# Giving each block's activation rows their own distance from the weights in SBUF

## The edit

The rows of each block start at a place of their own, in elements of 4 bytes: five starts in `xq`, five in `ffn`, whose low part begins 32 elements later than the high part as before. With the allocated sizes the weights then lie 48, 144, 176, 240 and 112 bytes behind the normalised rows of the five blocks, and 208, 160, 224, 48 and 112 bytes behind the hidden rows, modulo 256. The sizes of the rows, the weights and the instructions are the same.

```diff
-XROW_AT = 48
-HIDDEN_AT = (0, 32)
+XROW_AT = (52, 28, 20, 4, 36)
+HIDDEN_AT = (28, 40, 24, 4, 52)
+LOW_HIDDEN = 32
...
-    x_rows = (rows_at(xq["h"], XROW_AT, C), rows_at(xq["l"], XROW_AT, C), Q)
-    xs = [(xh, xl, B) if n == 2 * DEPTH else x_rows for n in range(NORMS)]
-    hid_rows = (rows_at(ffn["hh"], HIDDEN_AT[0], FC), rows_at(ffn["hl"], HIDDEN_AT[1], FC))
+    x_rows = [(rows_at(xq["h"], at, C), rows_at(xq["l"], at, C), Q) for at in XROW_AT]
+    xs = [(xh, xl, B) if n == 2 * DEPTH else x_rows[n // 2] for n in range(2 * DEPTH + 2)]
+    hid_rows = [(rows_at(ffn["hh"], at, FC), rows_at(ffn["hl"], at + LOW_HIDDEN, FC)) for at in HIDDEN_AT]
...
-            product(f"down{layer}", *hid_rows, Q, (hid_lo, FC * layer))
+            product(f"down{layer}", *hid_rows[layer], Q, (hid_lo, FC * layer))
...
-        product("down4", *hid_rows, Q, (hid_lo, FC * DEPTH))
+        product("down4", *hid_rows[DEPTH], Q, (hid_lo, FC * DEPTH))
...
-                    nc.scalar.copy(hid_rows[0][:, s + 2 * i, w], hid[:, s, w]).then_inc(hid_hi, 1)
+                    nc.scalar.copy(hid_rows[ffn_index][0][:, s + 2 * i, w], hid[:, s, w]).then_inc(hid_hi, 1)
...
-                V.tensor_tensor(hid_rows[1][:, s + 2 * i, w], hid[:, s, w],
-                                hid_rows[0][:, s + 2 * i, w].bitcast(F32), ALU.subtract).then_inc(hid_lo, 1)
+                V.tensor_tensor(hid_rows[index][1][:, s + 2 * i, w], hid[:, s, w],
+                                hid_rows[index][0][:, s + 2 * i, w].bitcast(F32), ALU.subtract).then_inc(hid_lo, 1)
```

## The computation

```python
for i in range(4):                          # first_block
    h = rmsnorm(x, norm_mix_g[i])
    x = x + mixer_i(h, ...)                 # h @ w_in is its first product
    x = x + swiglu(rmsnorm(x, norm_ffn_g[i]), f_w13[i], f_w2[i])
# second_block: one layer of the same kind, over 272 positions
h = h + _mixer(_rmsnorm(h, norm_mix_w[l]), w_in[l], ...)
h = h + _swiglu(_rmsnorm(h, norm_ffn_w[l]), w_ffn_gate[l], w_ffn_up[l], w_ffn_down[l])

def _swiglu(u, w_gate, w_up, w_down):
    return (jax.nn.silu(u @ w_gate) * (u @ w_up)) @ w_down     # 1024 -> 2 x 2816 -> 1024
```

## Baseline

| | |
|---|---|
| median time | 1778.13 us (two runs, 1777.78 and 1778.49) |
| time of the profiled execution | 1759.64 us |
| its span | 1757.8 us |
| mean granted TensorE clock | 0.988 |
| TensorE matmul, busy | 1698.9 us (97%), 13,776 matmuls |
| weight load | 1605.3 us (91%) |
| VectorE | 1227.2 us (70%) |
| ScalarE | 970.2 us (55%) |
| DMA | 290.15 MB, mean 165 GB/s |

### Profiler output for the unedited kernel

The page is one execution under the profiler, slowest core; times in us unless marked ns, Lnnn a source line. Parts: engine busy times, 40 slices in busy tenths (PEclk is TensorE's granted clock), DMA queues, the critical chain, the costliest instruction groups (busy, mean ns, idle before and its releaser), DMA issues.

```text
span 1757.8 us, 37337 instructions
## 1 busy us (share of the span) xinstructions
PE 1698.9 (97%) x13776; PEld 1605.3 (91%) x13776; DVE 1227.2 (70%) x2013; ACT 970.2 (55%) x1352; POOL 12.8 (1%) x20
## 2 busy tenths in 40 slices
PE   7999999998999999999999999999999999999997
PEld 7999999888999987569999999999999877799997
DVE  6887766586776587888776688776566665577764
ACT  4468744365775444207774445775454644468742
POOL 0000200000000000000000000000000000000000
PEclk9999999999999999999999999999999999999998
DMA  6567664533867554105666455667464431256662
GB/s 201 169 196 246 194 222 140 165 109 97 250 199 224 166 160 143 60 1 170 201 200 215 153 173 178 206 191 243 150 191 132 142 134 61 72 162 198 194 224 71
DMA packets 79545, 290.15 MB, mean 165 GB/s; under 512 B 9739, under 2 KB 12140, under 8 KB 79340
## 3 DMA queue, kind: packets, MB, share of 16 engines
q1 hardware_dynamic: 79468, 289.11, 52.6%
HBM read 288.03 MB, written 1.05 MB: 164 GB/s over the span
## 4 chain that ended last, share of the span: by engine, by line
PE 82%; DVE 12%; ACT 2%; issue 2%; DVEq 1%; DMA 0%; SPq 0%; ACTq 0%
PE bank L570 24%; PE bank L572 23%; PE bank L571 23%; DVE wlo L1516 3%; PE bank L858 2%; PE bank L845 1%; DVE rinv L1522 1%; DVE conv_cv L1625 1%; PE bank L799 1%; PE bank L954 1%; ACT whi L1148 1%; PE bank L1050 1%; DVE hy_z L1765 1%; PE bank L1023 1%; PE bank L1060 1%
## 5 line engine op out<-in xcount | busy, mean ns | idle before, releaser
L1148 ACT CAST whi<-raw 128x1024 fp32r<-128x1024 f32 (+1 forms) x490 | 538.5, 1100 | 332.8 <-PE bank L572 290.6
L570 PE MATMUL bank<-xq_h,whi 128*128 128x256 f32 x2384 | 667.1, 280 | 8.7 <-DVE wlo L1516 8.6
L572 PE MATMUL bank<-xq_h,wlo 128*128 128x256 f32 x2384 | 660.5, 277 | 0.0
L571 PE MATMUL bank<-xq_l,whi 128*128 128x256 f32 x2384 | 660.5, 277 | 0.0
L1516 DVE TENSOR_TENSOR wlo<-raw,whi 128x1024 fp32r<-128x1024 f32 (+1 forms) x491 | 629.1, 1281 | 5.3 <-ACT whi L1148 2.7
L570 PEld LDWEIGHTS bank<-xq_h,whi 128*128 128x128 f32 x2384 | 448.0, 188 | 19.8 <-DVE wlo L1516 13.1
L571 PEld LDWEIGHTS bank<-xq_l,whi 128*128 128x128 f32 x2384 | 448.2, 188 | 1.5 <-issue 1.5
L572 PEld LDWEIGHTS bank<-xq_h,wlo 128*128 128x128 f32 x2384 | 448.6, 188 | 0.0
L570 PE MATMUL bank<-ffn_hh,whi 128*128 128x256 f32 x880 | 242.9, 276 | 0.0
L571 PE MATMUL bank<-ffn_hl,whi 128*128 128x256 f32 x880 | 242.9, 276 | 0.0
L572 PE MATMUL bank<-ffn_hh,wlo 128*128 128x256 f32 x880 | 242.9, 276 | 0.0
(11 more groups left out here) (336 smaller groups left out, 2375.6 us busy)
## 6 DMA issues: line engine op xcount, KB each, us to landing
raw<-in_w SPq DMA_DIRECT2D x414, 512.0 KB, 3.6
raw<-in_w SPq DMA_DIRECT2D x80, 704.0 KB, 4.2
att_bias<-in_bias SPq DMA_DIRECT2D x4, 512.0 KB, 6.0
hy_w<-in_filt_w SPq DMA_DIRECT2D x8, 256.0 KB, 5.0
hy_decay<-in_decay SPq DMA_DIRECT2D x4, 512.0 KB, 4.3
mla_uq<-in_uq SPq DMA_DIRECT2D x1, 1152.0 KB, 5.2
x<-in_xT SPq DMA_DIRECT2D x1, 1024.0 KB, 5.9
out<-x SPq DMA_DIRECT2D x8, 128.0 KB, 2.0
```

The lines of the kernel that those rows point to most:

```text
L570: pe.matmul(ps, whi[:, slot, wc], hi[:, k, cols], start=first, stop=False)
L571: pe.matmul(ps, whi[:, slot, wc], lo[:, k, cols], start=False, stop=False)
L572: mm = pe.matmul(ps, wlo[:, slot, wc], hi[:, k, cols], start=False, stop=last)
L1148: nc.scalar.copy(slices(whi, p % RING, k, to), raw_slices(p % RING, k, to)).then_inc(panel_hi, 1)
```

## A guess before measuring

TensorE was taken to bound the kernel, busy for 97% of the span. The time before, 1778 us, plus 11 us for a quarter of the moved matmuls slowing gave 1789 us, range 1752 to 1840.

## On the chip

Run time went up by 1.7%.

The changed kernel took 1792.72 us (median of two executions, 1787.99 and 1797.45) against 1778.13 us. The quotient of these two medians is 1.0082, while the ratio on record is 1.0168, with an interval of 1.0095 to 1.0242; it cannot be worked out from the two executions of the kernel before that are listed. So the changed kernel is slower by about 1 to 2%. Ratios are taken over executions, without those over 1.5% above the fastest of their kernel, so they differ a little from the quotients of the medians.

What follows compares the result with a forecast made beforehand.

Steps and rivals of the forecast that it cites:

- The kernel is bound by TensorE's pace, and nothing else is moved: Whole kernel: TensorE busy 97% of the span; no instruction, byte or wait changes; ScalarE and VectorE write costs vanish behind products.
- The pace is not fixed: First product stretch, same distance: a matmul every 116.7 ns instead of 112, so an unlucky distance may add some 4 ns.
- the 112 and 116.7 ns: Start-to-start times from matmuls counted in 30 us: 267 in dense stretches, 257 in the first product stretch.
- A mixture: Moved matmuls: some distances harmless, some costly, nothing gained; a quarter of 10,224 lose 4.3 ns, 11 us.
- the term: The 11 us added for a quarter of the 10,224 moved matmuls losing 4.3 ns each.
- 1778 + 11 = 1789 us: Whole kernel: the time before plus the loss of a quarter of the moved matmuls; 0.50 for within 2%.
- The other side: Half the moved matmuls reach 107 ns, saving 29 us, for 1749 us; chance 0.15 for faster by over 2%.

Runs made afterwards that it cites:

- second comparison: The changed kernel again, unedited, timed in rounds beside the kernel before: 1788.19 us against 1765.33 us, ratio 1.014, interval 1.0072 to 1.0208.

## Looking back

### Why the prediction was right in its time and wrong in its sum

The changed kernel is slower by 1 to 2%. The main cause: at most of the new distances (from the rows' start to that of the weights, modulo 256 bytes), TensorE starts a matmul every 116.5 to 120.1 ns in the dense products of the feed-forward parts, where the distance of 64 bytes allows 113.3. In the traces the ten feed-forward stretches, an up and a down product in each block, grew from 905.6 to 944.0 us, by 38.4, and the spans by 37.9. That distance is what counts was shown by moving one operand at a time. With only the rows moved, to a distance of 224 bytes everywhere, the third block's down product took 61.5 us instead of 59.8; with only the weights moved to the same distance, 61.6; with both moved together and the distance kept at 64, 59.8, and the kernel's time had a ratio of 1.0001. All ten stretches were slow in each of the first two kernels, two of ten in the third. With all rows at 144 every down product took 59.8 to 59.9 us and the kernel 1753.51 us, 0.9928 of before.

Point by point:

- *The kernel is bound by TensorE's pace, and nothing else is moved.* Right. The changed kernel's VectorE and ScalarE are busy 1.3 and 3.6 us longer, and the spans differ by what TensorE's stretches differ.
- *The pace is not fixed: a stretch before already showed 281 ns records at the same distance, so an unlucky distance may add some 4 ns.* Right in direction, incomplete in kind. The 281 ns stretch is a second pace of the distance 64 itself, 117.8 ns. This pace turned up in the second block's feed-forward part when rows and weights were moved together, and in the fifth block's when the kernel before was traced again, with nothing else different in these blocks. The new distances added 3.2 to 6.8 ns. The count behind the 112 and 116.7 ns took in matmuls that were already under way at the edges of the window; the paces are 113.3 and 117.8 ns, and their difference hardly changes.
- *A mixture, a quarter of the 10,224 moved matmuls losing 4.3 ns, 11 us.* This is the step that failed in size. In the first trace nine of the ten feed-forward stretches lost, 6,864 of the 10,224 matmuls or two thirds: 22.7 us in the up products and 15.7 in the down products, which is 5.6 ns for each of them. Outside them the span changed by -0.5 us; the other 2,304 moved matmuls lie there, among products that were not moved, so this does not measure them alone. The second comparison, four executions beside seven, gives 1788.19 - 1765.33 = 22.9 us in the medians, twice the term.
- *1778 + 11 = 1789 us.* The time came close, with 1792.72 us, and 1788.19 in the second comparison, but by luck, because two errors cancel. The two executions of before that gave 1778 lay near the upper end of what that kernel takes: 31 later ones lie between 1753.13 and 1781.22 us, with a median of 1766.56. The sum began about 12 us too high and added about 12 too little.
- *The other side: some of the 112 ns is itself a cost of the present distance.* It did not come in that form: no dense stretch of any run had a mean pace under 113.3 ns. But the present distance did have a cost, its slow pace, which none of the ten stretches showed with all rows at 144 bytes; that kernel took 0.9928 of the time. How much of this gain is the slow pace saved is not shown, as the traces of the two kernels have the same 905.6 and 905.8 us in the ten stretches and differ elsewhere, in part in the granted clock (0.97 and 0.99 in the last block's mixer). The 1749 us given for this side also lay below the range's own lower end of 1752.

Two statements of the Trainium skill bear on this. "TensorE: Matmul & The Clock Gate", section "Step-by-step: what each phase is for", says that loading the next weights takes no SBUF read bandwidth from the running matmul. The runs make that doubtful for products like these: the pace depends on where the two operands lie relative to each other, 59.8 against 61.5 us for one product. They do not show that read bandwidth is what is lost. Where a reader must choose a placement, the measurement decides. "SBUF — State Buffer", section "SBUF: two separate sides", says that TensorE never waits for another engine's port there. The traces agree with it as far as they go: in the kernel with all rows at 144 bytes every one of the 880 records of the down products' high-by-high matmuls read 275 ns, while ScalarE and VectorE worked beside them.

What stays open: how the two reads meet, what picks one of a distance's paces, how much of an unchanged kernel's spread these paces make up, and whether 256 bytes is the period beyond the one pair of placements that differed by 256 and ran alike (124.3 us each for an up product). That it is the weight load against the moving rows is argued from the distance alone; no run took either read away. In the two traces of the changed kernel the distances 240 (120.8 and 126.1 us for an up product), 176 (125.9 and 127.6), 224 (61.5 and 63.4 us for a down product) and 112 (61.6 and 62.6) also had two paces each.

### What to carry to other kernels

Where TensorE streams without gaps and both operands step by multiples of the same power of two, the distance between their start addresses may be a tuning parameter that costs no work: try a few, and give all products the best one instead of one each. Here, in this one kernel, that was worth 0.7%. Judge it by the matmuls that start in a dense stretch, in more than one trace and not by two timings, because a stretch can fall into another pace and an unchanged kernel ranged over 28 us. Look at the granted clock of the other stretches too before a difference of a few us is put down to the placement. A placement that also narrows the spread is worth more than one that only has a good best case.

### What the runs showed of the hardware

- In dense stretches a fp32r matmul of 256 columns, each with its own weights, started every 113.3 ns at best, at the higher clock level of 2.4 GHz; that is 272 of its cycles. The slow pace of distance 64 was 117.8 ns, distance 224 gave 116.5, 117.8 or 120.1, and 144 only 113.3 in the feed-forward stretches (the up product of one block in two traces, all ten stretches in a third).
- A pace can hold over a whole product and into the next one: in the kernel moved by 96 bytes the second block's up and down products were both slow (125.9 and 62.2 us), and those of the third both back at the fast pace.
- Nearly equal records hide it: 276 against 281 ns for one matmul, but at 113.3 against 117.8 ns about 530 against 509 of them start in 60 us.
- Moving everything by the same 96 bytes changed nothing in the median: 1768.62 against 1766.56 us, a ratio of 1.0001.
